# Moves of rotated q and k features: who begins them, ScalarE or SyncE

### What does this kernel compute?

```python
h = rms_norm(x, pre_norm_g[0])
q, k, v, ga, pu, gb = split(h @ w_in)                    # even layer, x is 16 x 2048 x 1024
q, k = rope_partial(q), rope_partial(k)                  # first 32 of 128 features of a head
att  = moba_attention(q, k, v) * silu(ga)                # 4 heads, top 3 past blocks of 256 keys + own
pool = multiscale_pool(pu, pool_w, pool_scale) * silu(gb)
x = x + rms_norm(concat([att, pool]) @ w_out, post_norm_g[0])
# then the odd layer: S5 state space and Conformer convolution; the change does not touch it
```

### What was edited?

SyncE skips the tiles `j` = 2 and 3 and keeps `j` = 0 and 1. ScalarE, right behind its copy of a tile `j` = 2 or 3, waits for that copy to complete (`taken`), then for what made `qkU` free, and issues the four moves itself.

```diff
@@ SyncE
                     elif k in ("qk", "rot"):
                         u, c = it[1], it[2]
-                        if k == "qk" and it[3] == 0:
+                        if k == "qk" and it[3] in (0, 2, 3):
                             continue
@@ ScalarE
                             if c or u:
                                 e.wait_ge(qd[j], 64 * (4 * u + c))
                             e.activation(out=stg[:, j, :], in_=rb(it), func=AF.Copy).then_inc(r_free[BANK[it]], 1)
+                            if j >= 2:
+                                taken(e, it)
+                                if c == 0 and u >= 2:
+                                    e.wait_ge(a_s, NS * (u - 1))
+                                if c == 0 and u == 1:
+                                    for i in range(2):
+                                        e.wait_ge(cb_st[i], 64)
+                                for a in range(4):
+                                    e.dma_start(out=qkU[u % 2][32 * j:32 * j + 32, a, c * 512:(c + 1) * 512],
+                                                in_=stg[32 * a:32 * a + 32, j, :]).then_inc(qd[j], 16)
```

### What does the profiler show before the change?

How to read it: one execution, slowest core, us unless ns; L and a number is a source line. 1 busy time by engine, 2 the same in 40 slices (tenths; PEclk the granted TensorE clock), 3 DMA queues, 4 the chain that set the end, 5 groups by cost and what they waited for, 6 DMA issues and landing times.

```text
span 1747.1 us, 26751 instructions; the slowest of 8 cores (1725.8 to 1747.1 us)
## 1 busy us (share of the span) xinstructions
PE 1382.5 (79%) x7527; PEld 653.8 (37%) x7672; DVE 900.6 (52%) x1451; ACT 716.1 (41%) x1174; POOL 439.0 (25%) x526
## 2 busy tenths in 40 slices
PE   2766699969999998787999876679996468773895
PEld 1433344334434443342444333335552134441342
DVE  2544343245444334465675756745673267763643
ACT  3544254456644454464332325522234223334231
POOL 2311233523123432412334231200002000124022
PEclk9878899979999999898999998979997679996998
DMA  9255632573334112774435337698862677964666
GB/s 208 92 140 125 109 85 71 101 147 99 97 92 99 43 37 49 192 232 164 107 90 132 100 89 239 207 209 210 227 186 67 179 194 205 227 151 83 189 111 107
DMA packets 178206, 239.72 MB, mean 137 GB/s; under 512 B 23656, under 2 KB 137064, under 8 KB 177168
## 3 DMA queue, kind: packets, MB, share of 16 engines
q1 hardware_dynamic: 113760, 140.64, 26.1%
q0 software_dynamic: 18736, 51.21, 19.1%
q10 hardware_dynamic: 45568, 46.16, 9.8%
HBM read 186.60 MB, written 82.61 MB: 154 GB/s over the span
## 4 chain that ended last, share of the span: by engine, by line
PE 47%; DMA 15%; DVE 12%; issue 11%; ACT 6%; POOL 4%; ACTq 2%; SPq 1%; DVEq 1%; POOLq 0%
PE pR L924 13%; PE pR L1069 10%; DMA out<-prep 6%; PE pXY L1026 3%; PE pS L998 3%; DMA buf<-conv 3%; DMA buf<-g 2%; PE pR L1049 2%; PE pR L936 2%; DVE buf L652 2%; DMA poolw<-e_pool_w 2%; POOL lnt L1841 2%; PE pR L1151 2%; ACT snst L1336 1%; DMA buf<-prep 1%
## 5 line engine op out<-in xcount | busy, mean ns | idle before, releaser
L924 PE MATMUL pR<-hT,Wr 128*128 128x512 bf16 x1237 | 311.7, 399 | 35.6 <-ACT hT L1200 14.5
L1069 PE MATMUL pR<-hT,buf 128*128 128x512 bf16 x1097 | 273.0, 399 | 30.1 <-DVE t L1618 21.8
L1362 ACT ACTIVATE PTt<-pS,biasb 128x1024 bf16<-128x1024 f32 (+3 forms) x160 | 157.7, 985 | 146.0 <-PE pS L1003 92.4
L924 PEld LDWEIGHTS pR<-hT,Wr 128*128 128x128 bf16 x1280 | 123.7, 102 | 184.5 <-issue 70.8
L1069 PEld LDWEIGHTS pR<-hT,buf 128*128 128x128 bf16 x1120 | 111.3, 101 | 162.7 <-issue 59.8
L1049 PE MATMUL pR<-Wr 128*128 128x512 bf16 x435 | 109.7, 400 | 33.9 <-DVE prep L1569 30.6
L1218 ACT ACTIVATE tb<-pR 128x512 f32<-128x512 f32 x120 | 71.2, 595 | 141.0 <-PE pR L924 65.6
L1787 POOL TENSOR_TENSOR ost<-ost,half 128x1 f32<-128x1 f32 x64 | 36.4, 570 | 354.2 <-DVE ost L1573 325.4
L1751 POOL TENSOR_TENSOR ul<-ul 128x526 f32<-128x526 f32 (+3 forms) x80 | 88.9, 1112 | 128.0 <-ACT ul L1344 110.2
L1382 ACT ACTIVATE prep<-pR 128x512 bf16<-128x512 f32 x94 | 55.8, 593 | 127.7 <-PE pR L1049 98.1
L1026 PE MATMUL pXY<-PTt,buf 128*64 128x512 bf16 (+3 forms) x640 | 91.7, 365 | 13.6 <-ACT PTt L1362 13.1
(11 more groups left out here) (250 smaller groups left out, 2457.7 us busy)
## 6 DMA issues: line engine op xcount, KB each, us to landing
xb<-x SPq DMA_DIRECT2D x64, 512.0 KB, 5.1
out<-prep SPq DMA_DIRECT2D x32, 512.0 KB, 3.6
buf<-cs ACTq DMA_DIRECT2D x128, 128.0 KB, 4.8
out<-prep POOLq DMA_DIRECT2D x32, 512.0 KB, 5.8
Wr<-e_w POOLq DMA_DIRECT2D x40, 256.0 KB, 8.5
buf<-o_w POOLq DMA_DIRECT2D x40, 256.0 KB, 5.4
buf<-mat ACTq DMA_DIRECT2D x64, 160.0 KB, 4.5
buf<-conv ACTq DMA_DIRECT2D x64, 160.0 KB, 5.7
```

Source lines behind the costliest of these rows:

```text
L924: ins = e.matmul(rb(it), lhsT=w[:, q, :], rhs=hT[:, q, c * 512:(c + 1) * 512], start=(q == 0), stop=(q == 7))
L1069: ins = e.matmul(rb(it), lhsT=w1[n % 8][:, q, :], rhs=hT[:, q, c * 512:(c + 1) * 512], start=(q == 0), stop=(q == 7))
L1362: e.activation(out=PT[g % 2][:, :, off:512], in_=pS[:, :].rearrange("p (h t) -> p h t", h=2)[:, :, off:512], func=AF.Exp, scale=scale, bia ...
```

### How fast was the old version?

| | |
|---|---|
| time, median of 3 runs | 1775.34 us (1759.2 to 1777.93) |
| the profiled execution, its time | 1749.3 us |
| its span (slowest core) | 1747.1 us |
| PE busy | 1382.5 us (79%) |
| DVE busy | 900.6 us (52%) |
| ACT busy | 716.1 us (41%) |
| chain of waits, by engine | PE 47%, DMA 15%, DVE 12%, issue 11%, ACT 6%, SPq 1% |
| moves into `qkU` (L758) | 256 issues of 32 KB by SyncE, median 2.3 us to landing |
| `sq` (L1247) idle until moves landed | 22.3 us in 4 waits |

### What did the forecast say?

In the even layer TensorE sets the pace, ScalarE closely behind in the attention passes. Costs of 18 us and about 6 us, together +24 us, less savings of 15 us and perhaps 3 us, sum to +6 us: 1781 us, range 1757 to 1806.

### Faster or slower?

New time over old: 1.0199, so slower.

The change made the kernel slower. The median went from 1767.27 us (4 runs) to 1789.03 us (4 runs), and the ratio of the undisturbed executions is 1.0199, with a 95% interval of 1.0171 to 1.0228: about 35 us. (In some executions of either kernel one die runs slower at a lower granted clock, as in the one of 1839.26 us here, so the ratios compare undisturbed executions alone and differ from those of the medians.) The profiled execution took 1787.98 us, its span on the slowest core 1785.8 us (before: 1747.1 us).

The account below looks back on a forecast made before the run.

Parts of the forecast that it names:

- The mechanism and its sign: Even layer: 128 transfers move to ScalarE's queue, four behind each of 32 copies; exponentials start late and TensorE comes late.
- The price of a pair beside attention: Passes carrying attention: ScalarE held about 2.6 us behind each copy; 0.5 to 2.8 us a pair, 12 pairs give 18 us.
- The first pass: First pass of the even layer: its 4 pairs of copies were to cost about 6 us.
- The saving at the ends of the passes: Last moves of a pass, 8.22, 9.76 and 6.56 us: some 5 us saved each on their own queue, 15 us in all.
- SyncE's shorter series: SyncE's shorter series of issues was to save perhaps 3 us more.
- The strongest way to the other side: TensorE catches up with late exponentials in its slack, only savings at ends of passes are left: 1757 us; faster by over 1%: 0.17.

### Why was the prediction wrong?

I forecast 1781 us, +6 us on 1775, as the likeliest, with 49% for no change beyond 1% and 34% for slower. It came out 2.0% slower, some 35 us. That the median of 1789.03 us is near my number is luck: the 1775 us from which I started were high. The kernel before took 1752.04 us in the median of 23 later executions.

**The main cause.** Issuing takes ScalarE's own time. ScalarE takes its instructions in order, and four issues behind a copy of a tile of q and k took it 2.80 us in the mean, ahead of the exponential that TensorE waits for. TensorE's wait for exponentials went from 13.1 to 43.0 us on the slowest cores. Behind the longer waits TensorE's granted clock was lower, and its own work in the three passes beside attention took 12.4 us more, a third of what they lost. The cause was shown by making ScalarE do small useless activations for about as long (a hold of 3.05 us; in the change 2.74 us where it was read, about 2.9 us in the mean: 2.80 us of issues and 0.13 us ahead of them) while SyncE issued all moves as before: 2.4% slower, 42.3 us of such waits. The queue in which the moves lie was not it: with two of the four moves in ScalarE's queue they landed later still (3.2 us), but ScalarE was held only 1.75 us and the kernel lost 0.5%. The added waits were not it: with the waits on ScalarE and no issue, the time was 1745.31 us, ratio 0.9953.

**The mechanism and its sign: right as far as they went.** I said that the issues move onto ScalarE, that the exponentials come late, and that TensorE waits. That its clock falls behind the waits I had not said.

**The price of a pair beside attention: mis-sized, and this is the step that failed most.** The copies come in pairs, 12 of them in the three passes beside attention. I took 1.5 us in the mean, 18 us in all. The three passes grew by 39.3 us, 3.3 us a pair, with the small savings already taken off. Three things were wrong in it. I took 2.6 us for a hold, while at the pair that I had worked out the first was 2.74 us, and its series of issues took 2.45 us, the second series 3.03 us. I took slack for common that was used up after about 1.3 us of a hold (an estimate from the runs with four and with six small activations behind each copy), and used up by the first copy of a pair: at that pair TensorE waited 1.15 us, and then 2.34 us, for which I had 1 us again. And I had no term for TensorE's clock: behind the wait of 2.34 us its granted clock was 0.50, four products took 1.07 us instead of 0.62, and the pair cost 5.2 us with 3.5 us of waits. In the three passes the waits grew by 26.3 us and TensorE's busy time by 12.4 us. (That every step waits for an exponential, as I wrote, overstated it: before the change TensorE stood idle for one 14 times, 13.1 us in all.)

**The first pass: nearly right.** I had about 6 us for it; it grew by 5.0 us, with whatever was saved at its end taken off. With the change in the first pass alone the kernel took 1758.16 us, ratio 1.0027 (0.9999 to 1.0054).

**The saving at the ends of the passes: too large.** I looked for 15 us from a queue without large loads ahead, and 3 us from SyncE's shorter series. On the same core the last moves went from 8.22, 9.76 and 6.56 us to 5.55, 7.41 and 7.23 us, 4.35 us in all, and the squares' wait for moves fell from 16.7 to 9.3 us (medians of the cores). With the change in the last chunk of each pass alone, where the 15 us were looked for, the kernel took 1750.94 us, ratio 0.9992: no net gain. What SyncE's shorter series brought was not measured by itself. In the first 760 us ScalarE's queue carried nothing but these moves (6144 packets, 4.20 MB), and it still did not make the last moves land 5 us sooner each; the median over all of ScalarE's moves was 2.8 us, against 2.3 us before. The Trainium skill, page "DMA: Bandwidth & Descriptors", section "Issuing engines are not separate DMA queues", says that DMAs started by ScalarE, SyncE or GpSimd run on the same 16 DMA engines and interleave, so that issuing from several engines saves only the time of issuing. The trace agrees with it: the last moves still take 5.55 to 7.41 us from ScalarE's queue, which held nothing else. The same section calls the issuing time "usually small relative to the DMA itself"; for a series of four moves of 32 KB it is not so here: one issue took 0.61 us and four in a row 2.80 us, beside a landing in 2.8 us.

**The strongest way to the other side**, that TensorE catches up in its slack and only the savings are left (1757 us), did not come. The slack took up about 1.3 us of each hold, and even with half of the moves, a hold of 1.75 us, the kernel lost 0.5%.

### What carries over to other kernels?

Who issues a DMA pays for it with its own time: 0.6 us an issue here. On an engine that computes for the critical engine, an issue is to be reckoned as an instruction of that length, in its place in the order. Read the slack from the idle time ahead of the next instruction that matters, spend it once for a group of neighbouring instructions and not once for each, and count the rest in full. Where TensorE is made to wait, look at its granted clock behind the wait as well: here a third of the loss was there. Before a transfer is moved for the sake of its queue, see whether its landing depends on the queue at all.

### What did the runs show of the hardware?

ScalarE's series of four issues was not constant: 2.44 us at the least, and up to 5.31 us at 145.59 us, with one issue of 2.25 us in it (613 ns in the median of all). SyncE's issues show the same in the kernel before (590 ns in the median, 2283 ns at most). An engine that issues takes over that spread, too.

One small activation of 128 x 256 took 416 ns, and a chain of them, each waiting for the one before, went on every 0.51 us (six in 2.96 us): about 0.1 us from the end of one to the start of the next. Without such a wait the next instruction of ScalarE began about 0.1 us before the profiled end of the one ahead (a copy of 0.60 us at 417.68, the exponential at 418.17 us).

TensorE's granted clock fell behind a wait and came back while it worked. After 2.34 us of idleness it was 0.50 from 419.4 to 421.9 us and 1.00 from 424 us on; in the kernel with six small activations, after 2.01 us, it was 0.50 from 423 to 425 us and 1.00 from 427 us on. After the wait of 1.15 us in the same pair it was 1.00.
